# A hybrid decoder step: projection chunks moved into the last decode slots, and a reordered first turn

## The chip, the cores and the metric

One NeuronCore of a Trainium2 chip runs the whole program. The metric is the device time of one execution in microseconds (us). Before the change the median of three runs was 2784.7 us (2781.75 to 2792.43). One more execution was taken by the profiler: 2774.81 us, with a span from first to last instruction of 2773.1 us.

## The reference

One inference step of one decoder layer with d_model 2048, in float32. There are 16 meta tokens and 512 prompt tokens, and 8 running sequences of 4 new tokens, each with 4096 cached positions in a paged K/V cache of 8 heads of 128.

```
p = x @ w_in                                   # all tokens, 6664 columns
q, k, v (8 heads), conv inputs, mLSTM q, k, v, o, gates = split(p)
# stick-breaking attention, for the running sequences over 4096 cached keys + own keys
z = q.k * HEAD_DIM**-0.5 + bias
a = exp(log_sigmoid(z) + sum over later keys of log_sigmoid(-z))
h_att = a @ v
h = rms_norm(concat(h_att, short_conv, sigmoid(o) * mlstm)) * g_mix
x = layer_norm(ALPHA * x + h @ w_out)
u = relu(x @ w_up);  y = layer_norm(ALPHA * x + (u * u) @ w_down)
```

The outputs are both y's, the new keys and values, and the convolution and mLSTM states.

## The kernel before

The program runs four phases one after the other on one core: the projection together with the attention over the cache (`phase_project`), the mixers, the output projection, and the MLP. Only the first phase is touched. Every matrix product with weights is made of three products of split operands (high by high, low by high, high by low), lines L472 to L474.

**Chunks.** The projection is cut into 106 chunks. A chunk is 512 rows of w_in by 256 columns, that is two units of 128 output columns; four chunks complete a pair of units. Per chunk 512 KB of weights are loaded by ACT's DMA queue (`load_w`, L290) into one of three buffers, ACT makes the high part (`high`, L582), DVE the low part (`low`, L710), and PE runs 96 matmuls (`chunk`). When a pair is complete, ACT copies it out of PSUM (`evac`, L610 and L612) and stores it (`store`, L619).

**Slots.** The cache attention is cut into 64 steps: 8 sequences (b) of 8 steps (s). The program walks through slots k. Slots -16 to -1 hold only chunks. In slots 0 to 63 PE computes the scores of step k (`scores`, L505). From slot 9 on it multiplies the attention weights of step k - 9 by the values (`weigh`, L520), so the last sequence is weighed in slots 65 to 72. Keys come by an indirect gather on the POOL queue (two buffers of 2 MB) and are transposed by DVE (`k_transpose`, L727). Values come by SP's queue in halves of a step, 1 MB each in two DMAs (`load_v`, L318), into three buffers; for the last sequence into five. A half is loaded when the `weigh` half that used its buffer last is done.

**Chunks per slot.** `first_chunk(k)` places them: one in each slot up to 9, then 77 chunks evenly over slots 9 to 64 (one or two in each, 21 slots hold two), and the last `LIGHT` = 4 over slots 65 to 72: they fall in slots 66, 68, 70 and 72. In this text a slot with two chunks is a double slot.

**Turning.** When the scores of a sequence are complete, ACT makes probabilities (`probabilities`, L643), DVE runs the stick-breaking scan over them (`stick`, L734 to L745), PE transposes the result in two halves (`turn`, L533) into PSUM tile X, and ACT copies each half to the tile aT (`weights`, L651). `weigh` reads aT. In slot 9 + 8b PE runs turn half 0, the slot's chunks, turn half 1, scores, weigh. ACT's copies stand ahead of and behind the `high` of the next chunk. One slot later the output of the sequence before is turned back (`turn_output`, L541).

**End of the phase.** In slot 66 SP also loads two attention heads (`load_heads`, L335 and L339, seven DMAs) behind the values of that slot. The mLSTM gates are worked on by DVE in slot 66 (`gates_before_log`), by ACT in slot 67 (L689, L691: Exp and Ln, each with a table load), by DVE in slot 67 (`gates_scanned`, L772 to L788), by ACT in slot 68 (L694 to L696), and PE transposes them in slot 69 (`turn_gates`, L551 and L552). Every engine runs its instructions in the order in which they are written: slot by slot, and inside a slot as the code below shows. On ACT the gate work stands behind the `evac` and `store` of its slot.

Of the kernel before, what the change touches and what calls it, by code (L numbers as in the profile page):

```python
# [110 lines left out]
QCHUNK = 4 * (HA // 2)  # L111
LAG = NSTEP + 1
NSLOT = NB * NSTEP + LAG
LIGHT = 4
TAIL_SLOT = NB * NSTEP


def first_chunk(k):

    if k <= LAG:  # L120
        return QCHUNK + k
    if k <= NB * NSTEP + 1:
        return QCHUNK + LAG + (NCHUNK - QCHUNK - LAG - LIGHT) * (k - LAG) // (NB * NSTEP + 1 - LAG)
    return NCHUNK - LIGHT + LIGHT * (k - NB * NSTEP - 1) // (LAG - 1)

# [55 lines left out]
def phase_project(nc, dram, keep):  # L181
# [13 lines left out]
    with ExitStack() as ctx:  # L195
# [249 lines left out]
        def _(pe):  # L445
# [49 lines left out]
            def scores(k):  # L495
                b, s = divmod(k, NSTEP)
                pe.wait_ge(kt_done, k + 1)
                if s == 0:
                    pe.wait_ge(q_done, b + 1)
                if s % 4 == 0 and b > 0:  # L500
                    pe.wait_ge(p_done, 2 * b - 1 + s // 4)
                for g in range(2):
                    for db in range(4):
                        for j in range(NJ):
                            last = mm(S[32 * j:32 * (j + 1), s // 4, (s % 4) * P:(s % 4 + 1) * P], qd[:, j, g, db, :],  # L505
                                      kT[:, :, 2 * j + g, db, :], start=(g == 0 and db == 0), stop=(g == 1 and db == 3))
                last.then_inc(qk_done, 1)
# [45 lines left out]

            for k in range(-QCHUNK, NSLOT):
                b, s = divmod(k - LAG, NSTEP)
                if b >= 0 and s == 0:
                    turn(b, 0)
                for n in chunks_of(k):
                    chunk(n)
                if b >= 0 and s == 0:  # L560
                    turn(b, 1)
                if b > 0 and s == 1:
                    turn_output(b - 1)
                if 0 <= k < NB * NSTEP:
                    scores(k)
                if b >= 0:
                    weigh(k - LAG)
                if k == TAIL_SLOT + 5:
                    turn_gates()
# [3 lines left out]
        @block.scalar  # L573
        def _(ac):
            A = nc.scalar.activation

            def high(n):

                ac.wait_ge(raw_full[n % RAW], 16 * (n // RAW + 1))
                if n >= WH:  # L580
                    ac.wait_ge(chunk_done, n - WH + 1)
                A(wh[n % WH][:, :, :], raw[n % RAW][:, :, :], ACT.Copy).then_inc(hi_done, 1)  # L582

            high(0)
            ac.wait_ge(consts, 2)
            for x in stage:
                A(x[:, 0:NMETA], ident[:, 0:NMETA], ACT.Copy, scale=0.0)
            for n in range(XT):
                t, g = divmod(n, 4)
                t0, r = TT[t]  # L590
                ac.wait_ge(x_ps, n + 1)
                A(xh[:, 4 * g:4 * g + 4, t0:t0 + r], BANKS[n % 8][:, 0:4 * r].rearrange("p (k r) -> p k r", k=4),
                  ACT.Copy).then_inc(xh_done, 1)

            def evac(u):

                if u % 2 == 0 and u != U_GATE:
                    ac.wait_ge(unit0_done, u // 2 + 1)
                else:
                    ac.wait_ge(chunk_done, unit_chunks(u))  # L600
                at = half_columns(u, 0).start
                banks = G[:, 2 * (u % 2):2 * (u % 2) + 2, 0:(T - at) // 2]
                if u < HA:
                    A(qs[:, u, :], G[:, 2 * (u % 2) + 1, HALF_M - NS:HALF_M], ACT.Copy)
                n = place(u)
                if n >= STAGE:
                    ac.wait_ge(stored[n % STAGE], 16 * (n // STAGE))
                out = two(stage[n % STAGE][:, at:T])
                if U_MO <= u < U_GATE:
                    ins = A(out, banks, ACT.Sigmoid)  # L610
                else:
                    ins = A(out, banks, ACT.Copy, scale=(SCALE if U_MK <= u < U_MV else 1.0))  # L612
                ins.then_inc(evac_done, 1)

            def store(u):

                n = place(u)
                ac.wait_ge(evac_done, n + 1)
                ac.dma_start(dram["prj_scratch"][u], stage[n % STAGE][:, :]).then_inc(stored[n % STAGE], 16)  # L619

            def queries(b):

                if b == 0:
                    ac.wait_ge(xl_done, XT)
                    ac.wait_ge(evac_done, HA)
                else:
                    ac.wait_ge(qk_done, NSTEP * b)
                for quarter in range(4):
                    for db in range(4):
                        out = qd[32 * quarter:32 * (quarter + 1), :, 0, db, 8 * quarter:8 * quarter + NQ]  # L630
                        row, j = out.ap[0], out.ap[1]
                        out = bass.AP(out.tensor, out.offset, [row, j, [4 * 32 + NQ, 2], [1, NQ]])
                        ins = A(out, qs[32 * db:32 * (db + 1), :, NQ * b:NQ * (b + 1)].rearrange("p (j g) q -> p j g q", g=2), ACT.Copy)
                ins.then_inc(q_done, 1)

            def probabilities(b, half):

                ac.wait_ge(qk_done, NSTEP * b + 4 * half + 4)
                if b == 0 and half == 0:
                    ac.wait_ge(small_in, 16 * 8 * NJ)  # L640
                if b > 0 and half == 0:
                    ac.wait_ge(aT_ps, 2 * b)
                A(prob[:, 512 * half:512 * (half + 1)].rearrange("p (s i r) -> p s r i", s=4, r=NR),  # L643
                  S[:, half, :].rearrange("p (s r i) -> p s r i", s=4, r=NR), ACT.Sigmoid, bias=brow[:, 0:1], scale=SCALE).then_inc(p_done, 1)

            def weights(b, half):

                ac.wait_ge(aT_ps, 2 * b + half + 1)
                if b > 0 and half == 0:
                    ac.wait_ge(av_done, 2 * NSTEP * b)  # L650
                A(aT[:, 4 * half:4 * half + 4, :, :, :].rearrange("p s j w c -> p (s j w c)"), X[:, :], ACT.Copy).then_inc(aT_done, 1)  # L651

            def output(b):
                ac.wait_ge(av_done, 2 * NSTEP * (b + 1))
                if b > 0:
                    ac.wait_ge(oT_ps, b)
                A(o_sb[:, :], O[:, 0:2 * HD], ACT.Copy).then_inc(o_copied, 1)

            loaded = RAW
            for k in range(-QCHUNK, NSLOT):  # L660
                b, s = divmod(k, NSTEP)
                late, turning = divmod(k - LAG, NSTEP)
                if s == 0 and 1 <= b <= NB:
                    probabilities(b - 1, 1)
                if s == 0 and 0 <= b < NB:
                    queries(b)
                if late >= 0 and turning == 0:
                    if late > 0:
                        output(late - 1)
                    weights(late, 0)  # L670
                if s == 4 and 0 <= b < NB:
                    probabilities(b, 0)
                ahead = list(chunks_of(k + 1))
                for n in ahead[0:1]:
                    high(n)
                if late >= 0 and turning == 0:
                    weights(late, 1)
                for u in ending(k):
                    evac(u)
                for n in ahead[1:]:  # L680
                    high(n)
                for u in ending(k):
                    store(u)
                while loaded < min(NCHUNK, first_chunk(k + 2) + RAW):
                    load_w(ac, loaded)
                    loaded += 1
                if k == TAIL_SLOT + 3:
                    ac.wait_ge(gate_dve, 1)
                    A(lf, cf, ACT.Exp).then_inc(gate_act, 1)  # L689
                    ac.wait_ge(gate_act, 1)  # L690
                    A(x1, lf, ACT.Ln, bias=1.0).then_inc(gate_act, 1)  # L691
                if k == TAIL_SLOT + 4:
                    ac.wait_ge(gate_dve, 2)
                    A(drop, m_run, ACT.Exp, scale=-1.0)  # L694
                    A(enter, f[:, 0:NS], ACT.Exp)
                    A(small[:, 64:64 + NB], f[:, NQ - 1:NS:NQ], ACT.Exp).then_inc(gate_act, 1)  # L696
            output(NB - 1)
# [2349 lines left out]
```

## Time and profile before

| | |
|---|---|
| median of three runs | 2784.7 us |
| the profiled execution | 2774.81 us, span 2773.1 us |
| granted clock of TensorE, mean | 0.99 |
| TensorE (PE) busy | 2686.1 us (97%) |
| DVE busy | 1931.1 us (70%) |
| ACT busy | 1094.9 us (39%) |
| POOL busy | 339.3 us (12%) |
| DMA | 691.84 MB, mean 249 GB/s over the span |
| first phase | until about 955 us |

A row of the timeline gives start, duration, engine, line, operation, tiles and shape; a bracket at its end gives the engine's idle time ahead of it and what ended it. A row of the windows gives for a stretch (start:end, length) the busy time of PE, of its weight loads, of DVE, ACT and POOL, each with its number of instructions, then the granted TensorE clock as a share of full speed, the busy share of the 16 DMA engines (which can exceed 1 a little) and the bytes moved per second. SPq and ACTq are the sequencers of SP and ACT that issue DMAs.

### The profile page before, as it was taken

What the parts mean: (1) busy time and instruction counts of PE and PEld (TensorE: products, weight loads), DVE (VectorE), ACT (ScalarE), POOL (GpSimd) and SP (SyncE); (2) the same over time, 40 slices, a digit from 0 to 9 for tenths busy, and PEclk for the clock granted to TensorE, in tenths of its full rate; (3) what the DMA queues carried; (4) which work ended last, traced back from release to release, by engine and by line L of the source; (5) the groups of instructions that cost most, each with busy time, mean ns of one, the idle gap of its engine ahead of it and who ended that gap; (6) DMA issues with size and microseconds to landing.
All of it is one profiled execution on the core that took longest, in us unless ns stands there. A gap on an engine that the chain in (4) does not pass through costs nothing.

```text
span 2773.1 us, 58914 instructions
## 1 busy us (share of the span) xinstructions
PE 2686.1 (97%) x25059; PEld 2546.8 (92%) x25059; DVE 1931.1 (70%) x2366; ACT 1094.9 (39%) x1615; POOL 339.3 (12%) x357
## 2 busy tenths in 40 slices
PE   8999999999999898899999999999998999999998
PEld 8998988888899667799989999999998999999997
DVE  3374554554554386787987787788777888888887
ACT  3221221222221375445535555555553333333331
POOL 3011101111010131111102222222220000000000
PEclk9999999999999999999999999999999999999999
DMA  7889999999999862377536666666678757565732
GB/s 241 295 315 403 413 407 412 405 409 406 411 405 373 301 201 98 104 211 203 149 118 204 189 202 180 199 192 193 188 235 278 242 180 239 161 218 173 235 98 95
DMA packets 542216, 691.84 MB, mean 249 GB/s; under 512 B 25723, under 2 KB 467164, under 8 KB 531538
## 3 DMA queue, kind: packets, MB, share of 16 engines
q1 hardware_dynamic: 465042, 477.59, 52.2%
q0 software_dynamic: 13872, 141.28, 12.5%
q10 hardware_dynamic: 63040, 69.21, 7.3%
q8 instruction: 198, 3.24, 0.5%
q14 instruction: 64, 0.52, 0.1%
HBM read 589.21 MB, written 98.79 MB: 248 GB/s over the span
## 4 chain that ended last, share of the span: by engine, by line
PE 47%; DVE 1%; DMA 1%; SPq 1%; issue 0%; ACT 0%; DVEq 0%; ACTq 0%
PE big_G L2390 15%; PE big_G L2392 15%; PE big_G L2391 15%; DMA raw<-in_w_down 1%; PE big_G L2499 1%; SPq L2245 0%; DMA raw<-in_w_up 0%; PE big_G L2495 0%; PE big_G L2497 0%; PE big_G L2496 0%; DVE raw L2679 0%; DVE wl L2667 0%; DVE base L2679 0%; SPq L2261 0%; DVE big_xl L2687 0%
## 5 line engine op out<-in xcount | busy, mean ns | idle before, releaser
L472 PE MATMUL prj_G<-prj_xh,prj_wh 128*128 128x280 f32 (+1 forms) x1696 | 500.5, 295 | 1.7 <-issue 1.7
L474 PE MATMUL prj_G<-prj_xh,prj_wl 128*128 128x280 f32 (+1 forms) x1696 | 495.2, 292 | 0.0
L473 PE MATMUL prj_G<-prj_xl,prj_wh 128*128 128x280 f32 (+1 forms) x1696 | 494.2, 291 | 0.0
L727 DVE STREAM_TRANSPOSE prj_kT<-base 128x4096 f32<-128x4096 f32 x64 | 284.4, 4444 | 259.3 <-PE prj_S L505 259.3
L2528 ACT ACTIVATE wh<-raw 128x768 fp32r<-128x768 f32 (+1 forms) x294 | 279.6, 951 | 373.0 <-PE big_G L2392 199.4
L2667 DVE TENSOR_TENSOR wl<-raw,wh 128x768 fp32r<-128x768 f32 (+1 forms) x294 | 329.6, 1124 | 119.8 <-ACT wh L2528 119.6
L472 PEld LDWEIGHTS prj_G<-prj_xh,prj_wh 128*128 128x128 f32 x1696 | 321.3, 189 | 25.9 <-issue 24.4
L2390 PE MATMUL big_G<-big_xh,wh 128*128 128x272 f32 x1168 | 338.7, 290 | 3.4 <-ACT base L2531 1.7
L2392 PE MATMUL big_G<-big_xh,wl 128*128 128x272 f32 x1168 | 338.2, 290 | 0.0
L2391 PE MATMUL big_G<-big_xl,wh 128*128 128x272 f32 x1168 | 336.5, 288 | 0.0
L2390 PE MATMUL big_G<-ff_window,wh 128*128 128x272 f32 x1116 | 322.6, 289 | 7.1 <-DVE wl L2667 7.1
L2392 PE MATMUL big_G<-ff_window,wl 128*128 128x272 f32 x1116 | 322.6, 289 | 0.0
L2391 PE MATMUL big_G<-ff_window,wh 128*128 128x272 f32 x1116 | 321.5, 288 | 0.0
L474 PEld LDWEIGHTS prj_G<-prj_xh,prj_wl 128*128 128x128 f32 x1696 | 321.4, 189 | 0.0
L473 PEld LDWEIGHTS prj_G<-prj_xl,prj_wh 128*128 128x128 f32 x1696 | 321.1, 189 | 0.0
L710 DVE TENSOR_TENSOR prj_wl<-prj_raw,prj_wh 128x1024 fp32r<-128x1024 f32 x106 | 127.1, 1209 | 179.0 <-ACT prj_wh L582 178.6
L582 ACT ACTIVATE prj_wh<-prj_raw 128x1024 fp32r<-128x1024 f32 x106 | 111.6, 1059 | 333.7 <-DMA prj_raw<-in_w_in 264.7
L2679 DVE TENSOR_TENSOR raw<-raw 128x1024 f32<-128x1024 f32 (+1 forms) x220 | 237.5, 1098 | 5.4 <-DVE big_wl L2667 0.5
L2390 PEld LDWEIGHTS big_G<-big_xh,wh 128*128 128x128 f32 x1168 | 220.0, 188 | 3.8 <-DVEq L2726 1.9
L2391 PEld LDWEIGHTS big_G<-big_xl,wh 128*128 128x128 f32 x1168 | 220.4, 189 | 0.0
L2392 PEld LDWEIGHTS big_G<-big_xh,wl 128*128 128x128 f32 x1168 | 219.8, 188 | 0.0
L2390 PEld LDWEIGHTS big_G<-ff_window,wh 128*128 128x128 f32 x1116 | 211.6, 190 | 8.1 <-DVE wl L2667 8.1
(484 smaller groups left out, 6035.2 us busy)
## 6 DMA issues: line engine op xcount, KB each, us to landing
prj_v_nat<-in_cache_v SPq DMA_DIRECT2D x242, 512.0 KB, 8.1
raw<-in_w_up SPq DMA_DIRECT2D x128, 512.0 KB, 4.4
u_scratch<-base SPq DMA_DIRECT2D x60, 952.0 KB, 6.6
ff_window<-u_scratch SPq DMA_DIRECT2D x70, 816.0 KB, 7.3
prj_raw<-in_w_in ACTq DMA_DIRECT2D x103, 512.0 KB, 17.8
raw<-in_w_down SPq DMA_DIRECT2D x120, 384.0 KB, 4.7
raw<-in_w_out SPq DMA_DIRECT2D x60, 512.0 KB, 4.9
ff_left_over<-in_w_down SPq DMA_DIRECT2D x80, 192.0 KB, 6.4
```

Source lines behind the costliest of these rows:

```text
L472: mm(out, w_hi[:, k, m], xh[:, k0 + k, cols], start=(first and k == 0), stop=False)
L473: mm(out, w_hi[:, k, m], xl[:, k0 + k, cols], start=False, stop=False)
L474: last = mm(out, w_lo[:, k, m], xh[:, k0 + k, cols], start=False, stop=(end and k == nk - 1))
L582: A(wh[n % WH][:, :, :], raw[n % RAW][:, :, :], ACT.Copy).then_inc(hi_done, 1)
L710: V.tensor_tensor(wl[n % WH][:, :, :], raw[n % RAW][:, :, :], wh[n % WH][:, :, :].bitcast(F32), ALU.subtract).then_inc(lo_done, 1)
L727: V.transpose(flat(kT[:, :, :, :, :].rearrange("p r h b i -> p r (h b i)")), flat(k_nat[k % 2][:, :, :]))\
L2390: mm(out, w_hi, x_hi, start=start, stop=False, skip_group_check=onto)
L2391: mm(out, w_hi, x_lo, start=False, stop=False, skip_group_check=onto)
L2392: return mm(out, w_lo, x_hi, start=False, stop=stop, skip_group_check=onto)
L2528: A(ring(ring_h, n, wide), src, ACT.Copy).then_inc(hi_done, 1)
L2667: V.tensor_tensor(ring(ring_l, n, wide), src, ring(ring_h, n, wide).bitcast(F32), ALU.subtract).then_inc(lo_done, 1)
L2679: V.tensor_tensor(out, in0, in1, op).then_inc(sum_done, 1)
```

## The change

`LIGHT` becomes 6: the chunks of slots 9 to 64 become 75 (19 double slots), and slots 66, 67, 68, 70, 71 and 72 each hold one chunk; slots 65 and 69 hold none. For the first sequence, in slot 9, PE runs its chunk ahead of turn half 0, then scores, then turn half 1, then weigh; ACT makes both copies behind the evacuation and stores of that slot. For the other sequences the order of turns, chunks and copies is the same, but ACT's second copy now stands behind the `evac` of its slot instead of ahead of it.

```diff
-LIGHT = 4
+LIGHT = 6
...
             for k in range(-QCHUNK, NSLOT):
                 b, s = divmod(k - LAG, NSTEP)
-                if b >= 0 and s == 0:
+                if b > 0 and s == 0:
                     turn(b, 0)
                 for n in chunks_of(k):
                     chunk(n)
-                if b >= 0 and s == 0:
+                if b == 0 and s == 0:
+                    turn(b, 0)
+                if b > 0 and s == 0:
                     turn(b, 1)
                 if b > 0 and s == 1:
                     turn_output(b - 1)
                 if 0 <= k < NB * NSTEP:
                     scores(k)
+                if b == 0 and s == 0:
+                    turn(b, 1)
                 if b >= 0:
                     weigh(k - LAG)
...
-                if late >= 0 and turning == 0:
-                    if late > 0:
-                        output(late - 1)
+                if late > 0 and turning == 0:
+                    output(late - 1)
                     weights(late, 0)
                 if s == 4 and 0 <= b < NB:
                     probabilities(b, 0)
                 ahead = list(chunks_of(k + 1))
                 for n in ahead[0:1]:
                     high(n)
-                if late >= 0 and turning == 0:
-                    weights(late, 1)
                 for u in ending(k):
                     evac(u)
+                if late > 0 and turning == 0:
+                    weights(late, 1)
                 for n in ahead[1:]:
                     high(n)
                 for u in ending(k):
                     store(u)
+                if late == 0 and turning == 0:
+                    for half in range(2):
+                        weights(0, half)
```

## Rows read from the trace of the kernel before

**Rows 1.** Windows, slots 10 to 53 and 54 to 64.

```profile
212.00:762.00 550.00, 542.08 (x7147) 485.79 (x7146) 292.15 (x161) 119.22 (x198) 61.56 (x44) 1.00 1.03 408
762.00:902.00 140.00, 140.00 (x1786) 126.20 (x1785) 68.97 (x44) 27.28 (x44) 15.38 (x16) 1.00 0.99 389
```

**Rows 2.** Waits of PE, 225 to 903 us: total, times, longest.

```profile
PE prj_O L520 <- DMA prj_v_nat<-in_cache_v: 7.7, 8, 1.8
```

**Rows 3.** DMA issues, 225 to 880 us: engine, count, KB each, us to landing.

```profile
prj_raw<-in_w_in ACTq DMA_DIRECT2D x71, 512.0 KB, 20.8
prj_scratch<-prj_stage ACTq DMA_DIRECT2D x36, 280.0 KB, 10.7
```

**Rows 4.** Timeline, PE, a slot with one chunk: from chunk start to next scores.

```profile
852.31 0.40 PE L472 MATMUL prj_G<-prj_xh,prj_wh 128*128 128x280 f32 x1
...
858.68 1.96 PE L505 MATMUL prj_S<-prj_kT,prj_qd 128*32 128x128 f32 x64
```

**Rows 5.** Timeline, PE, slots 8 and 9, chunk rows left out.

```profile
193.88 1.95 PE L505 MATMUL prj_S<-prj_kT,prj_qd 128*32 128x128 f32 x64
...
199.79 0.66 PE L533 MATMUL prj_X<-ident,prj_prob 128*128 128x128 f32 x4 [3.96 <-DVE prj_prob L745]
...
208.54 1.95 PE L505 MATMUL prj_S<-prj_kT,prj_qd 128*32 128x128 f32 x64
210.31 1.91 PE L520 MATMUL prj_O<-prj_v_nat,base 128*8 128x256 f32 x32
```

**Rows 6.** Timeline, DVE, slot 8: the transpose of the keys of slot 9.

```profile
199.65 4.44 DVE L727 STREAM_TRANSPOSE prj_kT<-base 128x4096 f32<-128x4096 f32 x1
```

**Rows 7.** Timeline, PE, slots 65 to 72, chunk rows left out.

```profile
912.24 0.38 PE L541 MATMUL prj_X<-ident,prj_o_sb 128*128 128x128 f32 x2
...
931.84 1.90 PE L520 MATMUL prj_O<-prj_v_nat,base 128*8 128x256 f32 x16 [6.21 <-DMA prj_v_nat<-in_cache_v]
933.66 1.09 PE L551 MATMUL prj_S<-ident,prj_kT 4*128 4x4 f32 x10
...
942.40 1.91 PE L520 MATMUL prj_O<-base 128*8 128x256 f32 x32
...
954.61 0.44 PE L541 MATMUL prj_X<-ident,prj_o_sb 128*128 128x128 f32 x2 [0.50 <-ACT prj_o_sb L657]
```

**Rows 8.** Timeline, SP's queue, slots 66 and 67.

```profile
919.08 4.33 SPq L339 DMA_DIRECT2D base<-prj_scratch  x6
924.18 1.44 SPq L318 DMA_DIRECT2D prj_v_nat<-in_cache_v  x2
```

**Rows 9.** Timeline, ACT, slots 64 to 69: stores, gates, a high part.

```profile
900.54 0.99 ACTq L619 DMA_DIRECT2D prj_scratch<-prj_stage  x2
...
914.54 0.67 ACT L689 ACTIVATE prj_kT<-prj_kT 4x560 f32<-4x560 f32 x1 [5.86 <-DVE prj_kT L766]
915.23 1.28 ACT L691 ACT_TABLE_LOAD   x1
...
924.10 0.67 ACT L694 ACTIVATE prj_kT<-prj_kT 4x560 f32<-4x560 f32 x1 [5.61 <-DVE prj_kT L788]
...
924.90 1.99 ACT L582 ACTIVATE prj_wh<-prj_raw 128x1024 fp32r<-128x1024 f32 x2
```

**Rows 10.** Timeline, DVE, slots 67 to 69: first step of the scan, a low part.

```profile
917.23 0.73 DVE L772 SCALAR_TENSOR_TENSOR prj_kT<-prj_kT 4x560 f32<-4x560 f32 x1 [0.82 <-ACT prj_kT L691]
...
925.97 1.22 DVE L710 TENSOR_TENSOR prj_wl<-prj_raw,prj_wh 128x1024 fp32r<-128x1024 f32 x1 [1.91 <-ACT prj_wh L582]
```

**Rows 11.** Windows of 5 us around three waits of PE.

```profile
200.00:205.00 5.00, 5.00 (x29) 5.00 (x28) 5.00 (x2) 1.54 (x2) 0.64 (x1) 0.66 0.31 113
755.00:760.00 5.00, 5.00 (x99) 4.25 (x97) 0.97 (x1) 1.58 (x2) 0.78 (x1) 1.00 1.07 437
760.00:765.00 5.00, 3.21 (x36) 2.45 (x33) 4.96 (x4) 1.06 (x1) 0.12 (x1) 1.00 1.00 413
930.00:935.00 5.00, 3.17 (x28) 1.74 (x29) 0.19 (x3) 0.00 (x0) 0.00 (x0) 0.50 1.02 419
```

## The prediction

> **What bounds the kernel now.** I read the windows first, then the waits, then the timeline of each engine around the two places that are edited. PE sets the pace of the whole span; in slots 10 to 53 it is busy 542.08 of 550 us, and in slots 54 to 64 all 140 of 140 us [rows 1]. So the most that can be won is what it waits. In the edited phase these are four things. (a) Eight waits for values, 7.7 us together, none over 1.8 us [rows 2]. (b) 3.96 us in slot 9 for the scan of the first sequence, and a slow chunk behind it [rows 5]. (c) 6.21 us in slot 69 for the last half of a value step [rows 7]. (d) Again a slow chunk behind that. Beside PE stands a second limit: in slots 10 to 53 the DMA engines are busy 1.03 of their time at 408 GB/s, against 0.99 and 389 GB/s in slots 54 to 64 [rows 1]. So in the first of these stretches PE and DMA are both full, and PE waits a little for values; in the second only PE is full. That is what the argument turns on.
>
> **Prices.** A chunk takes 858.68 - 852.31 = 6.4 us [rows 4]. It brings 512 KB of weights, and a completed unit stores 280 KB [rows 3].
>
> **Part 1, slot 9.** Before, scores end at 193.88 + 1.95 = 195.8, PE waits 3.96 us, turns, runs its chunk, turns, and weigh starts at 210.31 [rows 5]. The chunk lies between 200.4 and about 208.0, 7.6 us instead of 6.4: in 200 to 205 the granted clock is 0.66, that is, partly at 1.2 GHz instead of 2.4 [rows 11], after an idle stretch of 4 us. After the change the chunk follows the scores at once and ends at 195.8 + 6.4 = 202.2. Its weights are ready, since DVE's low part comes ahead of the scan. Turn half 0 (0.6) is then free, as the scan ended at about 199.7. Scores of slot 9 are late next: they need the transposed keys, which DVE has at 199.65 + 4.44 = 204.1 [rows 6], a wait of 1.3 us. Then scores to next instruction take 210.31 - 208.54 = 1.8 and turn half 1 takes 0.6, and weigh starts at 206.5. Gain 3.8 us. ACT's two copies now stand behind the evacuation and the two stores, about 1.0 us after the chunk [rows 9]; the first is done near 204.4, before turn half 1 needs it at 206.0, and the cover is the keys' wait. If ACT were 2 us later, PE would lose about 0.4. The weight load of that slot waits behind the copies on ACT's queue, until about 207.3 instead of 210: no loss. Value loads and the next key transpose start about 4 us earlier too. Bounds: gain 3.8 if what follows moves with it, 0 if the DMA queue swallows it.
>
> **Part 2, slots 10 to 64 have two chunks less.** PE's work falls by 2 x 6.4 = 12.7 us. DMA falls by two weight loads and two unit stores that now come later, 1.05 + 0.57 = 1.62 MB, at 408 GB/s 4.0 us. If PE alone sets the time, the stretch gets 12.7 shorter; if DMA alone, 4.0, and the rest comes back as more of the 7.7 us of value waits. The rows speak for a mixture. One of the two chunks leaves slots 54 to 64, where PE is full and DMA has room (389 against 408); the other leaves slots 10 to 53, where both are full. I take the middle, 8.3, and keep both ends.
>
> The page "HBM Reference" of the Trainium skill (Specifications) says that a core streaming alone measures about 425 GB/s. At PE's own pace slots 10 to 53 would ask for (224.4 - 0.8) MB in 550 - 7.7 - 6.4 = 536 us, 417 GB/s, so by the page PE alone would set the time. The trace has 437 GB/s in one stretch of 5 us but 413 in the next, in which PE waits 1.79 us [rows 11], and 408 over 550 us [rows 1]; it does not reach the page's figure for long. What this would mean for the sum is the first rival below.
>
> **Part 3, slots 65 to 72 have two chunks more.** The walk goes in the old trace's time. Slots 65 and 66 are as before, up to 912.24 + 0.4 for turning and 1.8 for weigh: 914.4 [rows 7]. New chunk in slot 67 to 920.8, weigh 922.6, chunk of slot 68 to 929.0, weigh 930.8, weigh of slot 69 to 932.6. Its last value half landed at 931.8 [rows 7]. SP issues it at 924.18, held up not by its buffer but by the six head loads, 919.08 to 923.4 [rows 8]; that stays so, hence the half is needed when it lands. The wait of 6.21 is gone, 932.7.
>
> What is late next is the gate work. ACT now evacuates units 48 and 49 in slot 67 instead of slot 64, and its Exp and Ln stand behind that. Chunk end 920.8, stores 1.0 (900.54 + 0.99 with the chunk ending at 900.5), a weight load about 0.5, table load 1.28: Exp at 923.6 instead of 914.54. From Exp to DVE's scan 917.23 - 914.54 = 2.7, from there to ACT's last exponentials 924.10 - 917.23 = 6.9, and these take 924.90 - 924.10 = 0.8: ready at 934.0 [rows 9, 10]. PE turns the gates (1.1) at 934.0, a wait of 1.3. Behind the exponentials stands the high part of slot 70's chunk, then DVE's low part: 925.97 + 1.22 - 924.90 = 2.3, ready at 936.3 [rows 9, 10], PE waits 1.2 more. So slot 70 starts at 936.3 instead of 933.66 + 1.09 = 934.75. From there the old trace takes 19.9 us to 954.61, with a chunk of 942.40 - 934.75 = 7.7 at a granted clock of 0.50 in 930 to 935 [rows 7, 11]; the new order has one chunk more, 6.4. If the clock holds, the old excess of 1.3 goes: 936.3 + 19.9 + 6.4 - 1.3 = 961.3, 6.7 later than 954.61. If it falls again: 8.0 later. The two idle pieces of 1.3 and 1.2 us with 1.1 us of tiny transposes between them lie between the wait of 1.79 at clock 1.00 and the one of 3.96 at 0.66 [rows 5, 11]; I take the middle, 7.4.
>
> **Part 4, ACT's second copy behind evac in slots 17, 25, ... 65.** Cost 0: weigh in these slots needs only the first copy, PE still runs scores (1.95) ahead of it, and an evacuation and a copy of some 0.6 each fit there. With that cover gone it would be 0.6 in the two such slots that end a pair.
>
> **Sum.** -3.8 - 8.3 + 7.4 = -4.7 us: the profiled execution would go from 2774.8 to 2770.1. The shown median, 2784.7, lies 9.9 above that execution, so the runs should have a median of 2780.0. Later phases start earlier and are otherwise the same.
>
> **Rivals.**
> A. PE keeps the pace everywhere. DMA carries 417 GB/s and value waits stay at 7.7 us. For it: 437 GB/s in a 5 us stretch, no wait at all in slots 54 to 64, eight short waits otherwise. Against: a DMA share of 1.03 with 408 GB/s [rows 1, 11]. Sum: -3.8 - 12.7 + 6.7 = -9.8, 2774.9.
> B. The slower side: values come late. One chunk fewer in slots 10 to 64 makes two neighbouring one-chunk slots the rule, and every half that is issued in one of them must land within one such slot, about 10 us. If DMA is the bound throughout, value waits grow from 7.7 to 7.7 + 12.7 - 4.0 = 16.4 us, and to 20.2 if the queue swallows slot 9's gain as well. The change turns slower from 7.7 + 3.8 + 12.7 - 7.4 = 16.8 us of value waits on. With 20.2 and the clock fallen in slot 70: -3.8 - 12.7 + 12.5 + 8.0 = +4.0, 2788.7. For it: DMA full since slot 10, and weight loads that take 20.8 us to land [rows 1, 3]. Against: no wait in slots 54 to 64.
> C. The edit of slot 9 gives nothing because ACT's copies come late or the keys do: the first part is 0 instead of -3.8, sum -0.9, 2783.8. The walk leaves 1.6 us of room for ACT.
>
> **How the numbers follow.** Chances: forecast (-2 to -8) 0.50, A 0.20, B 0.20, C 0.10. The likeliest has its own range 2777 to 2783. The runs before spread over 2781.75 to 2792.43, so a median of new runs may lie a few us off by itself. A and B reach to 2774.9 and 2788.7; with some of that spread the range is 2768 to 2791. 0.5% of 2784.7 is 13.9 us, about what a measurement of this kernel can tell from no change. No case reaches that: even all waits and slow chunks of the phase, 7.7 + 4.0 + 1.2 + 6.2 + 1.3 = 20.4 us, would have to go with nothing in their place. Chances: faster 0.04, same 0.93, slower 0.03.
>
> **What would show it.** Part 1: no gap of 4 us on PE in slot 9, a wait of about 1.3 ahead of the scores, weigh near 206.5 and a granted clock of 1.00 in 200 to 205. Part 2: slot 64's weigh, which ends with the second stretch at 902 [rows 1], ends about 12 earlier (3.8 + 8.3), with 10 to 14 us of value waits; A shows under 9 us of waits, B over 16. Part 3: from there to the last turn 59.7 us instead of 954.6 - 902.3 = 52.3, no wait of 6 us for values, two short waits around the gates' transposes with ACT's Exp about 9 us later than before, relative to slot 66. What would make the forecast wrong: value waits well off 12 us, a gap in front of slot 70 much longer than 2.5 us, or waits that let the clock fall in the middle of the decode.

## The result, and the profile after

The changed kernel has a median of 2823.68 us (2817.01 to 2829.48, four runs) against 2785.7 us (2781.75 to 2792.43, four runs): ratio 1.0129, interval 1.0109 to 1.015. It is slower by about 38 us; the forecast was 2780.0 and the range ended at 2791. The profiled execution took 2821.61 us (span 2819.9), 46.8 more than that of before, which lay about 11 below its median; so differences between the two traces are some 9 us larger than those between the medians.

All of it is in the first phase. Its last turn ends at 1002.9 us instead of 955.1 (+47.9). The later phases together have the same length to within 1.1 us. Ends of `weigh`, read from the PE timeline:

| | before | after | stretch up to it longer by |
|---|---|---|---|
| slot 9 | 212.2 | 210.0 | -2.2 |
| slot 15 | 285.0 | 291.7 | +8.9 |
| slot 64 | 902.3 | 940.4 | +31.4 |
| start of last turn | 954.6 | 1002.5 | +9.8 |

The kernel after in the same stretch of time, which now holds slots 10 to 50 instead of 10 to 53 (columns as in [rows 1]):

```profile
212.00:762.00 550.00, 514.00 (x6616) 456.04 (x6616) 269.32 (x150) 107.27 (x184) 51.85 (x41) 0.97 0.98 381
```

In [rows 1] PE was busy 542.08 of the same 550 us at a clock of 1.00. Now it is 514.00 at 0.97. The DMA rate fell too, from 408 to 381 GB/s: the engine that looked full moves less than it can. So there are stretches in which PE waits for data and others in which the DMA engines have nothing to load.

What PE waited for, 205 to 941 us (total, times, longest), to be held against [rows 2]:

```profile
PE prj_O L520 <- DMA prj_v_nat<-in_cache_v: 35.7, 14, 5.5
PE prj_X L533 <- DVE prj_prob L751: 7.2, 4, 3.2
```

Value waits are 35.7 us instead of 7.7, and there is a second kind: turns that wait for the scan, 7.2 us. Where the value waits fall is the first clue. I went through the timeline slot by slot. A slot with one chunk takes 10.0 us, a double one 16.1. Every value wait of over 1 us is in the second of two neighbouring one-chunk slots: slots 10 (5.0), 13 (2.0), 16 (4.6), 22 (5.5), 28 (2.6), 37 (1.5), 40 (4.3), 46 (4.5), 52 (2.5) and 61 (1.7).

There are four scan waits: 3.2 us in slot 33, 2.7 in slot 57 and two under 1 us. The two long ones come from late data too, by way of the weights. In slot 32 the block of weights lands at 517.2 after ACT has waited 9.5 us for it, the low part follows, and the scan stands behind the low part on DVE:

```profile
517.23 1.06 ACT L586 ACTIVATE prj_wh<-prj_raw 128x1024 fp32r<-128x1024 f32 x1 [9.49 <-DMA prj_raw<-in_w_in]
518.32 1.23 DVE L716 TENSOR_TENSOR prj_wl<-prj_raw,prj_wh 128x1024 fp32r<-128x1024 f32 x1 [10.88 <-ACT prj_wh L586]
```

The edit of slot 9, on PE, slots 8 to 10, chunk rows left out (before: [rows 5]):

```profile
195.32 1.95 PE L505 MATMUL prj_S<-prj_kT,prj_qd 128*32 128x128 f32 x64
...
205.59 1.95 PE L505 MATMUL prj_S<-prj_kT,prj_qd 128*32 128x128 f32 x64 [1.51 <-DVE prj_kT L733]
...
208.06 1.91 PE L520 MATMUL prj_O<-prj_v_nat,base 128*8 128x256 f32 x32
...
224.11 1.90 PE L520 MATMUL prj_O<-prj_v_nat,base 128*8 128x256 f32 x16 [5.01 <-DMA prj_v_nat<-in_cache_v]
```

Slot 9 does what was forecast. `weigh` starts 12.7 us after the scores of slot 8 instead of 16.4. One slot later, though, stands a wait of 5.01 us that was not there before. The second load of the half that it waits for was issued at 211.43 by SP and needed 12.6 us. The windows around it:

```profile
200.00:205.00 5.00, 4.08 (x33) 3.84 (x31) 5.00 (x2) 1.54 (x3) 0.00 (x0) 1.00 0.66 254
225.00:230.00 5.00, 5.00 (x33) 4.15 (x26) 1.23 (x1) 1.06 (x1) 0.00 (x0) 0.61 1.09 445
```

The granted clock is 1.00 in 200 to 205, as forecast (0.66 before, [rows 11]). But it falls to 0.61 behind the new wait, that is, partly to 1.2 GHz instead of 2.4, and slot 11 takes 1.1 us more.

Now the windows of single slots: 16 (one-chunk, with a wait of 4.6), 17 (double) and 18:

```profile
291.70:307.30 15.60, 11.02 (x149) 8.76 (x145) 13.93 (x12) 5.11 (x16) 0.94 (x1) 0.89 1.00 408
307.30:325.90 18.60, 18.60 (x205) 17.37 (x201) 3.22 (x3) 3.58 (x5) 0.94 (x1) 0.91 0.85 324
325.90:336.10 10.20, 10.20 (x151) 8.97 (x147) 5.55 (x3) 3.28 (x4) 1.65 (x1) 1.00 0.92 305
```

Slot 17 in the kernel before, with one chunk there:

```profile
301.10:312.00 10.90, 10.90 (x157) 9.67 (x154) 5.64 (x3) 3.58 (x5) 1.65 (x1) 1.00 1.06 410
```

This is the mechanism in four rows. In slot 16 the DMA engines are full, at 408 GB/s, and PE waits. In slots 17 and 18 PE never waits, and the DMA moves 324 and 305 GB/s: while PE stood still the loads in flight filled the buffers, and by the code nothing can be loaded ahead until one comes free. The DMA time that is missed there doesn't come back. In the kernel before no slot from 11 to 61 has a DMA share under 1.00 (386 to 422 GB/s). In the changed one the share is 0.81 to 0.93 in twelve slots from 11 to 48: eleven stand within two slots behind a value wait of 2.6 us or more, and the twelfth is slot 33 with its scan wait of 3.2.

The tail, PE in slot 69 (before: [rows 7]):

```profile
973.15 1.89 PE L520 MATMUL prj_O<-prj_v_nat,base 128*8 128x256 f32 x16 [3.62 <-DMA prj_v_nat<-in_cache_v]
```

and the window behind the wait:

```profile
975.00:980.00 5.00, 5.00 (x33) 4.97 (x30) 2.06 (x7) 1.28 (x1) 0.00 (x0) 0.52 1.02 411
```

### The profile page after: what moved, and what is told of

It reads as the page before. It is cut to its first block and busy times, and to the rows that moved or that the text cites. A ratio compares the mean times of both kernels' runs of the same rounds, so it can differ in the third digit from the quotient of the medians.

```text
span 2819.9 us, 58914 instructions
## 1 busy us (share of the span) xinstructions
PE 2701.4 (96%) x25059; PEld 2554.6 (91%) x25059; DVE 1931.3 (68%) x2366; ACT 1095.1 (39%) x1615; POOL 332.4 (12%) x357
## 3 DMA queue, kind: packets, MB, share of 16 engines
q0 software_dynamic: 13872, 141.28, 12.6%
```

## The experiments

**Which edit costs the time.** Theory: the number 6. Rival: slot 9's new order.

```diff
 LIGHT = 4
-                if b >= 0 and s == 0:
+                if b > 0 and s == 0:
                     turn(b, 0)
                 for n in chunks_of(k):
                     chunk(n)
-                if b >= 0 and s == 0:
+                if b == 0 and s == 0:
+                    turn(b, 0)
+                if b > 0 and s == 0:
                     turn(b, 1)
...
```

> Only the second edit: LIGHT stays 4, slot 9 of the first sequence runs its chunk ahead of turn half 0. Theory L (values of the odd half land late because the first slots' key gather, weights and values now share the DMA engines in slot 10): value waits of about 5 and 2 us appear in slots 10 and 13 as in the changed kernel, slot 15 ends 5 us later than before, the rest is as before: 5 to 8 us slower than before. Theory S (the new order shifts the phase of all later loads, and this persists to slot 64): nearly all of the loss is here, +30 us or more, with value waits of about 35 us. Theory P (my forecast of part 1): 3.8 us faster.

Measured: 0.9997 (0.9985 to 1.001). The waits in slots 10 and 13 came (4.2 and 1.8 us), the loss of 5 to 8 us did not, and a gain of 3.8 us (0.9986) would lie at the very edge of the interval. So the new order costs nothing that shows and is not what made the kernel slower. The two others have the old turns and copies and only this, with 6 and with 5:

```diff
-LIGHT = 4
+LIGHT = 6
```

> Only the first edit: LIGHT = 6, slot 9 in its old order. Theory L (pairs of neighbouring one-chunk slots, 18 instead of 14 and now in every period of three slots, make the second half of the values late): value waits near 28 us in slots 16 to 61, slow chunks behind each wait over 2.5 us, about 32 us slower than before. Theory S: value waits stay near 8 us and the time is within 5 us of before.

Measured: 1.0112 (1.0083 to 1.0141), nearly the whole of 1.0129. Its value waits in slots 9 to 64 (39.8 us, the longest 5.6) are close to those of the full change, and so is its rate in 212 to 762 us (386 against 381 GB/s).

> LIGHT = 5 in the old order: 76 chunks over slots 9 to 64, 16 pairs of neighbouring one-chunk slots. Theory L: value waits between those of LIGHT 4 (8 us) and LIGHT 6 alone (28 us), 14 to 20 us, and the time 8 to 18 us over before. A capacity limit (DMA bytes over a fixed rate, theory C): value waits 8 + 6.4 - 2 = 12 us and the time within 3 us of before.

Measured: 1.0035 (1.002 to 1.005), value waits 23.3 us. Neighbouring pairs of one-chunk slots number 14, 16 and 18 with 4, 5 and 6; with 6 the order double, one, one repeats from slot 11 on almost without a break. The time rises by 0.35% for the first chunk moved and by 0.77% for the second, while PE's work in the phase stays the same.

**Placement or amount?** The 77 chunks of the kernel before, placed as the change places its 75; the two others go into slots 61 and 63. Work, bytes and tail are those of before.

```diff
-        return QCHUNK + LAG + (NCHUNK - QCHUNK - LAG - LIGHT) * (k - LAG) // (NB * NSTEP + 1 - LAG)
+        return QCHUNK + LAG + (NCHUNK - QCHUNK - LAG - 6) * (k - LAG) // (NB * NSTEP + 1 - LAG) + (k > 61) + (k > 63)
```

> The kernel before, 77 chunks in slots 9 to 64 and 4 behind, but placed as with LIGHT 6 (one double slot, two single ones, and so on), the two chunks that are left over in slots 61 and 63. Work and bytes are those of before. Theory K+C with the pattern as the trigger: value waits of 25 to 40 us up to slot 61, as in the changed kernel, and 25 to 40 us slower than before. Theory A (it is the lower number of chunks that costs, PE being faster than the DMA): waits as before, and within 5 us of before.

Measured: 1.0102 (1.0068 to 1.0136).

```profile
PE prj_O L520 <- DMA prj_v_nat<-in_cache_v: 31.0, 12, 5.4
```

The rate in 212 to 762 us is 387 GB/s. So it is the placement: the phase as a whole has the work and the bytes of before. One thing moved with the pattern. Slots 10 to 60 hold 68 chunks here, as in the changed kernel, instead of 70, so there is 12.7 us less work for PE and 4.0 us less for DMA to set against the same keys and values. By volume alone that could cost at most the difference, 8.7 us; measured are about 28.

**Is the DMA short of capacity?** From chunk 21 on only half of each weight block is loaded (the products of the other half use old data, so the output is not the reference's).

```diff
+                if n >= QCHUNK + 2 + RAW:
+                    src, out = w_in[:, CK * part:CK * part + CK // 2, 2 * P * p:2 * P * (p + 1)], raw[n % RAW][:, 0:CK // 2, :]
```

> The changed kernel, but from chunk 21 on each weight load brings only the first half of its rows (256 KB instead of 512; the output is then not the reference's). PE's work is the same. Theory L and theory C both say that value waits fall: the DMA engines have 21 MB, 51 us at 410 GB/s, less to do. With the waits gone the decode goes at PE's pace: 50 to 55 us under the changed kernel, that is 10 to 18 us under before. If the value waits stay over 20 us, the DMA load of the weights is not their cause (then the size or order of the key gather, or the one-slot lead of the values alone, is).

Measured: 1.0049 (1.0031 to 1.0068).

The DMA share in 212 to 762 us is 0.93, at 362 GB/s, and PE still waits 31.3 us for values in the phase, 28.9 of them up to slot 64 (35.7 in the changed kernel). Both theories had them nearly gone and the kernel faster than before: a miss. The load of the DMA engines over the whole stretch is a part of the loss, but not what makes the waits.

**Does the key gather crowd out the values?** The DMA queues of the changed kernel, 212 to 762 us (packets, MB, share of the 16 engines), and one issue row (count, KB each, us to landing):

```profile
q1 hardware_dynamic: 23609, 85.97, 39.9%
q0 software_dynamic: 5966, 86.74, 38.1%
...
prj_v_nat<-in_cache_v SPq DMA_DIRECT2D x163, 512.0 KB, 10.9
```

163 loads of 0.524 MB are 85.5 MB, so q1 carries the values; q0 is the gather, and q10 (36.11 MB in 32590 packets) weights and stores. Keys come in packets of 86.74 MB / 5966 = 14.5 KB on average, values in packets of 3.6 KB, weights and stores of 1.1 KB. The half for slot 16 was issued as two loads, at 291.65 and 293.03; the second landed at 305.4 and ended the wait of 4.6. While the half was in flight, 291.65 to 305.4 us:

```profile
q0 software_dynamic: 228, 3.31, 57.5%
q1 hardware_dynamic: 409, 1.51, 26.9%
```

The gathers move more than twice as much as the values that PE waits for. In single stretches it is more one-sided: in 290 to 295 us, the first third of which lies ahead of the issue of this half, q0 has 86.9% and q1 3.1%, in 295 to 300 us 28.6% and 51.2%. Experiment: the same keys by four gathers of 4 KB rows instead of one of 16 KB rows, in the changed kernel and in the kernel before.

```diff
-                G_.indirect_dma_start(out=flat(k_nat[n % 2][:, :, :]), out_offset=None, in_=cache,
-                                      in_offset=bass.IndirectOffsetOnAxis(ap=key_rows[:, n:n + 1], axis=0))
+                for r in range(NR):
+                    G_.indirect_dma_start(out=k_nat[n % 2][:, r, :], out_offset=None, in_=cache,
+                                          in_offset=bass.IndirectOffsetOnAxis(ap=key4[:, r, n:n + 1], axis=0))
```

> The changed kernel, but each key gather of 2 MB is made of four gathers of 512 KB whose rows are 4 KB, as those of the values, instead of one with rows of 16 KB. The bytes are the same. Theory K (the DMA engines serve the queues packet by packet, so a gather with 16 KB packets takes 340 of 400 GB/s while it runs and the values get 11 to 70, which makes the half that has only one one-chunk slot to land late): value waits fall from 35.8 to under 15 us by slot 64 and the time by 20 to 45 us. Theory M (the one-slot lead of that half alone, whoever shares): value waits stay within 8 us of the changed kernel's and so does the time. Either could be masked if POOL issues too slowly; then the transposes wait for keys.

Measured: 1.0047 (1.0029 to 1.0066), so 0.82 of the changed kernel's 1.29% are gone. Waits up to slot 64, rates, and the two queues while the half for slot 16 was in flight (290.87 to 301.9 us):

```profile
PE prj_O L526 <- DMA prj_v_nat<-in_cache_v: 23.7, 17, 2.9
```

```profile
212.00:762.00 550.00, 528.24 (x6935) 470.24 (x6934) 284.84 (x157) 113.28 (x190) 192.45 (x172) 0.99 1.03 400
```

```profile
q0 software_dynamic: 622, 2.24, 50.1%
q1 hardware_dynamic: 374, 1.40, 31.1%
```

The longest wait up to slot 64 is 2.9 us instead of 5.5, and the rate is back at 400. The half for slot 16 lands in 11.0 us instead of 13.8, with 2.24 MB of keys moved beside it instead of 3.31. Behind its wait of 1.9 us, slots 17 and 18 move 407 and 396 GB/s instead of 324 and 305. Fewer chunks are slow, but not none: the double slots 11, 14 and 29 have one, behind waits of 2.9, 2.0 and 2.1 us, and cost 3.1 us more together. Behind the one in slot 13:

```profile
265.00:270.00 5.00, 5.00 (x35) 5.00 (x34) 1.18 (x2) 0.93 (x1) 2.94 (x4) 0.84 1.04 413
```

The waits are not fewer, and sum to 23.7, between what the two theories had said. One thing isn't separated here. POOL issues the four small gathers one after another, over 5 to 7 us, so the keys are asked for less abruptly as well as in smaller packets.

> The kernel before with the key gathers in 4 KB rows. Theory K: value waits go, 5 to 15 us faster. Theory M: within 4 us of before.

Measured: 1.0002 (0.9988 to 1.0017). Where waits are short anyway, smaller gather rows bring nothing: the value waits are 11.3 us, none over 1.8, and the rate in 212 to 762 us is 403 against 408 GB/s.

**Both together**, small gather rows and half the weights (output again not the reference's, for the missing weights):

> The changed kernel with half weight loads (from chunk 21 on, 256 KB, the output is then not the reference's) and key gathers in 4 KB rows together. Half weights alone left value waits of 29 us by slot 64 at a DMA share of 0.93 (room, but 16 KB key packets), 4 KB keys alone 24 us at 1.03 (no key packets, but no room). Theory K+C (late halves have two causes, the key packets and the full DMA engines, and either is enough): with both gone the waits fall under 5 us and the time goes to PE's pace, 12 to 20 us under before. If one further cause exists (the one-slot lead itself): 15 us or more of waits remain.

Measured: 1.0015 (0.9997 to 1.0032), with 23.7 us of value waits, none over 2.6. This was a miss: I had expected next to none. The windows of its slots 12 and 13, the first and the second of a pair, say where it comes from:

```profile
240.60:250.70 10.10, 10.10 (x149) 8.88 (x146) 5.67 (x3) 3.25 (x5) 4.46 (x4) 1.00 0.83 259
250.70:262.90 12.20, 10.12 (x145) 8.61 (x145) 7.91 (x4) 0.52 (x1) 4.46 (x4) 1.00 1.03 411
```

It is so throughout. The first slots of the pairs up to slot 61 move 258 to 348 GB/s at a share under 1, the second ones 403 to 414 at a share of 1.02 or more (slot 10 alone has 357 at 0.98). Keys and values alone would account for the full second slots: a one-chunk slot lasts 10.0 us and uses up 4.19 MB of them, 419 GB/s, which the DMA does not reach. And the first slot could have helped, since it has DMA time to spare, but three half buffers for values hold one slot and a half, and by the code the next half can't be issued sooner. So what remains is the short lead of the values more than a lack of rate. This is read from the windows and worked out, not isolated by a run.

**Deeper value buffers.** Four buffers instead of three; their memory is taken from the weights, which keep two high-part and two low-part buffers instead of three of each. On the changed kernel and on the kernel before.

```diff
-VR, EXTRA = 3, 2
+VR, EXTRA = 4, 2
-    RAW, WH, STAGE = 3, 3, 3
+    RAW, WH, STAGE = 3, 2, 3
```

> The changed kernel with four value buffers instead of three (room from the split weights, two buffers of each part instead of three): every half has two slots to land. Theories K and M: the value waits nearly vanish (under 8 us by slot 64), the slow chunks too, and the decode goes at PE's pace, 40 to 55 us under the changed kernel, 5 to 15 us under before. Theory C (DMA bytes over capacity): waits of at least 16 us remain and the gain is 20 us or less. If two buffers of split weights are too few, PE waits for DVE's low part ahead of chunks instead.

Measured: 1.0063 (1.0046 to 1.008).

> The kernel before with the same four value buffers and two split-weight buffers. Theories K and M: its 7.7 us of value waits in the decode go (in the median run more, since the profiled run was 10 us under the median), 8 to 18 us faster than before, and about as fast as the changed kernel with four buffers. Theory C: no change beyond 3 us.

Measured: 1.0018 (0.9999 to 1.0038).

In both, value waits up to slot 64 are 0.0, and others take their place: in the changed kernel six turns wait for the scan (31.8 us, the longest 9.8), which stands behind a low part whose weights are late, and in the kernel before six chunks wait for an evacuation (21.7 us, the longest 10.1), held up the same way on ACT. The values' lead is gained at the cost of the weights. Whether that comes from the DMA order alone or also from the buffer taken away, these two runs don't separate. Both forecasts, 40 to 55 us under the changed kernel and 8 to 18 us under before, were misses.

**The tail.** The kernel before with the loads of the two heads moved behind slot 69's values.

```diff
-                if k == TAIL_SLOT + 2:
+                if k == TAIL_SLOT + 5:
```

> The kernel before, but SP loads the two heads behind the values of slot 69 instead of slot 66. In before the half that slot 69 waits 6.2 us for is issued at 924.2, 4.9 us behind its turn, because the seven head loads stand ahead of it. If SP's queue is what makes it late: the wait falls to about 1.5 us, the clock does not fall in slot 70 (1.3 to 1.5 us), 5 to 7 us faster. If the DMA engines are what makes it late: within 2 us of before.

Measured: 0.9973 (0.9956 to 0.9991), 2781.13 us: a little faster than the kernel before, clear of no change. The wait of 6.21 that [rows 7] has in slot 69 is gone, and slots 65 to 72 take 45.6 us instead of 51.8, the chunk behind it running at full clock. A wait of 2.1 us for the last values of slot 72 is new.

> LIGHT 4, the new order in slot 9, key gathers in 4 KB rows and the heads later. The new order saves 3.7 us in slot 9 and gave back 5 us in slot 10 (wait of 4.2 and a slow chunk) with 16 KB keys; with 4 KB keys the wait was 2.9 and the clock did not fall. Expected: 1 us gained there, 0 to 2 from smaller waits, 5 to 7 from the heads: 6 to 10 us faster than before.

Measured: 0.9982 (0.9968 to 0.9996), 2781.72 us, about 5 us faster than before where 6 to 10 were expected: no more than the moved loads alone. The expectation took it that small gather rows had kept the clock up behind the wait of 2.9 us in slot 10; in fact slot 11 was slow by 0.6 us there, and by 1.1 here.

## Why the prediction was wrong

**Part 1, slot 9.** Right in itself. Forecast: keys' wait 1.3, gain 3.8, clock 1.00. Measured: 1.51, 3.7, 1.00. I had written "0 if the DMA queue swallows it" as the lower bound. It swallowed more than that in the profile: slots 10 and 11 are longer by 6.0 and 1.1 us, the order-only kernel has a wait of 4.2 there too, and as a whole it measures 0.9997, too coarse to tell a gain of 3.8 us from none. The step left out that a stretch of PE made shorter pulls all later demands forward while the loads already in flight stay; that reading is argued from the profile.

**Part 2, slots 10 to 64. This step failed.** Forecast -8.3 with 10 to 14 us of value waits. Measured 730.4 us (940.4 - 210.0) instead of 690.1, so +40.3. Against PE's -12.7 stand 28.0 more of value waits (35.7 - 7.7), 7.2 of waits for the scan, 10.3 in eight slow chunks behind the long waits, and the remaining 7.5 mostly as about 1 us by which a slot with a long wait is longer than its recorded idle time (slot 16: 15.6 - 10.0 - 4.6 = 1.0). Three errors of mine made it.
1. I treated DMA as a volume, 1.62 MB less at 408 GB/s. The order of the work inside 36 us decided. One double and two one-chunk slots need 15.25 MB (12.58 of keys and values, four weight loads of 0.524, two stores of 0.287) in 36.1 us, 422 GB/s, and of that the one-chunk slots come last. The experiment with the old 77 chunks in the new places shows that this alone gives 1.0102, about 28 us, where the volume bound of Part 2 allows 8.7.
2. I took 408 GB/s as what the DMA does when it is asked for more. It gives 408 in the waiting slot and 305 to 324 in the two behind it, since by the code nothing can be loaded while all buffers are full. A late slot is paid with lost DMA time.
3. I let the clock hold throughout this stretch. In the changed kernel chunks were slow by 0.6 to 1.6 us behind every value wait of 2.6 us and more and behind scan waits of 3.2 and 2.7. The prediction had named this as a sign of being wrong, and gave it no term.

The gather in large packets was not in the prediction at all. With smaller rows the longest waits are 2 to 3 us instead of 5, and 0.82 of 1.29% is returned.

The page "DMA: Bandwidth & Descriptors" of the Trainium skill (Queues, rings and completion order) says that each DMA engine goes round the queues that have work and drains a whole packet of one before it turns to the next. By that rule a queue with large descriptors gets more bytes per turn; the trace agrees in direction (57.5% for the keys against 26.9% for the values while the half for slot 16 was in flight, 50.1% against 31.1% with small rows), though it doesn't show the turns themselves. The page "HBM Reference" of the Trainium skill (Specifications) with its 425 GB/s for a core streaming alone, which I had weighed, would just have fed the 422 GB/s of the new order. The slots of the changed kernel that I read stayed at 417 and below.

**Part 3, the tail.** Near in size: forecast 59.7, or +7.4; measured 62.1, +9.8. The wait of 6.2 for values became 3.6 rather than 0: the half's first load was issued at 960.50 and its second landed at 973.1, 12.6 us later, where I had carried over the 7.6 us of before. The gates were ready behind it (ACT's last exponentials began at 971.94), so their waits did not show. The clock fell, as in the dearer of my two cases (0.52 in 975 to 980, slow by 1.7).

**Part 4.** Nothing speaks against cost 0: no turn waits for a copy except in slot 65, 0.8 us as before. It was not measured by itself; LIGHT 6 without and with the new order and copies measures 1.0112 and 1.0129, which lie within each other's intervals.

**The rivals.** B had the right mechanism, neighbouring one-chunk slots in which each half must land within one slot, and a turning point, slower from 16.8 us of value waits, that no run contradicts. Its price was wrong. It bounded the waits at 20.2 by the DMA's volume; they were 35.7, with 25 us of other losses beside them. A is out. C's sum for slot 9 (nothing gained) is close to what the order-only kernel measures, but not for C's reason: keys and ACT were in time, the values of slot 10 were not.

What stays open is how the 23.7 us that remain with small gather rows divide between the short lead and the rate (a fourth value buffer that costs no weight buffer would tell), whether the packets of the gather or its abrupt issue makes the long waits, and why the wait in slot 16 is 4.6 us and in slot 19 only 0.3, though both are second in a pair.

## What to carry to other kernels

Where two engines are both full on average, look at the demand within the shortest repeating pattern of slots and at how far buffers can carry a surplus, not at totals: moving a little work away from an engine that paces the loads can make neighbouring light slots that the DMA can't feed. Put light slots apart. Before taking an average rate as a bound for a new order, ask whether the DMA can use its time behind a wait. With full buffers it couldn't here: 408 GB/s in the waiting slot, 305 two slots on.

## What the hardware showed that was not expected

- A gather with 16 KB rows beside value loads with 4 KB rows moved 3.31 MB while 1.51 MB of values came in, in the 13.8 us in which PE's next values were in flight. With 4 KB rows for both, in four gathers instead of one, it was 2.24 and 1.40 MB in 11.0 us, and the longest wait went from 5.5 to 2.9 us, at a higher rate (400 against 381 GB/s). Packet size and the spread of the issue were changed together.
- Value loads of 512 KB landed in a median of 10.9 us in 212 to 762 us of the changed kernel, and the last loads that slots 10, 16 and 69 waited for in 12.6, 12.4 and 11.5.
- Long value waits cost twice: in the changed kernel each of 2.6 us and more had a chunk at partly 1.2 GHz behind it (0.6 to 1.6 us). The length of the wait doesn't settle it. With small gather rows the waits of 2.0 us in slot 13 and 2.1 in slot 28 had a slow chunk behind them too (clock 0.84 in 265 to 270), while the changed kernel ran slots 14 and 53 at full clock behind waits of 2.0 and 2.5 us.
